# Two pairs of units of a pooling stage by seven quarter products

**Profiler page.** One profiled execution on the slowest core, in us unless ns is written; L12 is line 12 of the kernel. 1 busy time (PEld: TensorE's weight loads), 2 busy tenths in 40 slices (PEclk: granted clock), 3 DMA queues, 4 the chain that ended last, 5 costly groups with the idle time before them and its releaser, 6 DMA issues.

```text
span 1363.1 us, 24457 instructions
## 1 busy us (share of the span) xinstructions
PE 1345.3 (99%) x9730; PEld 1148.8 (84%) x9730; DVE 829.3 (61%) x1069; ACT 703.0 (52%) x1236; POOL 812.4 (60%) x601
## 2 busy tenths in 40 slices
PE   9999999999999999999999999999999999999998
PEld 7888787778899898988888887788888878999987
DVE  5135465465556887885545947344279857777732
ACT  4245566463457566665322578466473525445543
POOL 7643333563366876766655647854268856666782
PEclk9999999999999999999999999999999999999999
DMA  6332221221231223233333212200023222323232
GB/s 228 124 124 77 78 77 47 96 91 62 74 143 31 94 93 109 91 111 106 110 108 108 94 63 93 78 4 3 19 78 124 94 92 94 108 98 104 101 100 77
DMA packets 34517, 122.94 MB, mean 90 GB/s; under 512 B 3824, under 2 KB 4336, under 8 KB 34288
## 3 DMA queue, kind: packets, MB, share of 16 engines
q1 hardware_dynamic: 33696, 119.31, 25.8%
q10 hardware_dynamic: 720, 2.20, 0.5%
HBM read 119.40 MB, written 2.10 MB: 89 GB/s over the span
## 4 chain that ended last, share of the span: by engine, by line
PE 89%; DVE 4%; POOL 2%; ACT 2%; issue 1%; DMA 1%; SPq 0%; ACTq 0%; DVEq 0%; POOLq 0%
PE ps L625 14%; PE ps L627 14%; PE ps L626 14%; PE ps L1516 3%; PE ps L1518 3%; PE ps L1517 3%; PE ps L1027 2%; PE ps L1029 2%; PE ps L1028 2%; PE ps L1584 1%; PE ps L1585 1%; PE ps L1586 1%; PE ps L752 1%; PE ps L777 1%; PE ps L765 1%; PE ps L981 1%
## 5 line engine op out<-in xcount | busy, mean ns | idle before, releaser
L2391 POOL TENSOR_TENSOR w_lo<-stage,w_hi 128x512 fp32r<-128x512 f32 x346 | 512.0, 1505 | 331.0 <-ACT w_hi L1615 325.8
L1615 ACT ACTIVATE w_hi<-stage 128x512 fp32r<-128x512 f32 x312 | 178.9, 623 | 114.7 <-DMA stage<-w 99.4
L625 PE MATMUL ps<-x_hi,w_lo 128*128 128x512 f32 x536 | 213.1, 398 | 0.0
L626 PE MATMUL ps<-x_lo,w_hi 128*128 128x512 f32 x536 | 208.9, 390 | 0.0
L627 PE MATMUL ps<-x_hi,w_hi 128*128 128x512 f32 x536 | 208.8, 390 | 0.0
L625 PEld LDWEIGHTS ps<-x_hi,w_lo 128*128 128x128 f32 x536 | 100.7, 188 | 23.9 <-issue 2.6
L627 PEld LDWEIGHTS ps<-x_hi,w_hi 128*128 128x128 f32 x536 | 100.6, 188 | 21.4
L626 PEld LDWEIGHTS ps<-x_lo,w_hi 128*128 128x128 f32 x536 | 100.7, 188 | 20.7 <-issue 1.0
L2594 POOL TENSOR_TENSOR w_lo<-stage,w_hi 128x512 fp32r<-128x512 f32 x44 | 75.3, 1741 | 54.3 <-DVE s_val L3386 54.3
L2447 POOL TENSOR_TENSOR w_lo<-stage,w_hi 128x512 fp32r<-128x512 f32 x32 | 55.3, 1760 | 34.2 <-DVE us_val L2991 34.2
L2698 DVE TENSOR_TENSOR_SCAN ps<-ps,self_one 128x512 f32<-128x512 f32 (+1 forms) x64 | 49.3, 817 | 26.2 <-ACT ps L1677 26.2
(11 more groups left out here) (557 smaller groups left out, 3836.0 us busy)
## 6 DMA issues: line engine op xcount, KB each, us to landing
stage<-w SPq DMA_DIRECT2D x210, 512.0 KB, 3.5
extra_stage<-w SPq DMA_DIRECT2D x6, 512.0 KB, 5.3
H<-xT SPq DMA_DIRECT2D x3, 512.0 KB, 8.5
mem<-memT SPq DMA_DIRECT2D x2, 512.0 KB, 10.5
pool_n<-pool_count ACTq DMA_DIRECT2D x1, 1024.0 KB, 5.6
outT<-outs SPq DMA_DIRECT2D x4, 256.0 KB, 2.0
outT<-outs SPq DMA_DIRECT2D x2, 384.0 KB, 2.7
stage<-w SPq DMA_DIRECT2D x2, 256.0 KB, 3.4
```

The costliest lines, as they stand in the source:

```text
L625: pe.matmul(out, wl, hi(k), start=first, stop=False)
L626: pe.matmul(out, wh, lo(k), start=False, stop=False)
L1615: act.activation(unit_hi(b)[:, cols], unit_stage(b)[:, cols], ACT.Copy).then_inc(whi_made, 1)
L2391: pool.tensor_tensor(unit_lo(b)[:, cols], unit_stage(b)[:, cols], unit_hi(b)[:, cols].bitcast(F32), ALU.subtract).then_inc(wlo_made, 1)
```

**Old kernel.**

- median of 3 runs: 1365.02 us (1364.02 to 1366.1)
- the profiled execution's own time: 1364.83 us
- its span in the trace: 1363.1 us
- TensorE matmul (PE): 1345.3 us, 99% of the span, 9730 matmuls
- TensorE weight load (PEld): 1148.8 us, 84%
- VectorE (DVE): 829.3 us, 61%
- GpSimd (POOL): 812.4 us, 60%
- ScalarE (ACT): 703.0 us, 52%
- granted TensorE clock: 0.999 of full speed

**Task.**

```python
h = rms_norm(x, pre_norm_w)
p = h @ w_in                                   # 1024 -> 4096 + 2176 columns + the gates
p_rwkv, p_conv, p_pool, p_gate = jnp.split(p, [...], axis=-1)

def pool_branch(p_pool, pool_w, pool_scale):
    u, z = jnp.split(p_pool, 2, axis=-1)       # 512 columns each
    ug = u.reshape(bsz, slen, 4, 128)
    csum = jnp.cumsum(ug, axis=1)
    for gi, win in enumerate((2, 4, 8, 16)):
        cg = csum[:, :, gi]
        prev = jnp.pad(cg, ((0, 0), (win, 0), (0, 0)))[:, :slen]
        outs.append((cg - prev) / jnp.minimum(t, win)[None, :, None] - ug[:, :, gi])
    pooled = jnp.stack(outs, axis=2)
    mixed = jnp.einsum('bsgc,gcd->bsgd', pooled, pool_w).reshape(bsz, slen, 512)
    return (mixed * pool_scale) * jax.nn.silu(z)

ys = jnp.stack([y_a, y_b, y_c], axis=0)
proj = jnp.einsum('nbsc,ncd->nbsd', ys, w_branch)
gates = jax.nn.sigmoid(p_gate.reshape(bsz, slen, 3, 1024))
merged = jnp.einsum('bsnd,nbsd->bsd', gates, proj)
```

**Patch.** The second and the fourth pair of the pooling stage are made by seven quarter products, with the sums of `x` that the gates use already; the routine for the feed-forward's pairs is made general and called for them. VectorE gets the four sums and three low parts of each such pair and two additions of a last quarter product; those of the first pair are put between the last operations of the last convolution tile. ScalarE's list of the stage is written anew, with the copies of accumulators; GpSimd's low parts of these units wait for the sums. The mixing product of the fourth pair moves from between the first two gate units to behind the second one. In the excerpt, lines that only renumber semaphores are left out.

```diff
+POOL_SEVENTHS = (1, 3)
...
+        pool_e = at("pool_e", [P, HS], 109.5)
...
+        ALL_SEVENTHS = SEVENTHS + len(POOL_SEVENTHS)
+        POOL_S = (0, 1, 3)
...
-            def up_pair(p):
-
-                n, b = UP_SEVENTHS.index(p), U0["up"] + 2 * p
+            def seven_products(n, b, t_his, t_los, s_his, s_los):
+
                 left, right = slice(0, UNIT // 2), slice(UNIT // 2, UNIT)
                 hi0, lo0, hi1, lo1 = (t[:, (b + d) % RING, :] for d in range(2) for t in (w_hi, w_lo))
                 B11, B21, B22 = ([t[:, QB * r:QB * r + QB, HALF[c]] for t in (x_hi, x_lo)] for r, c in ((0, 0), (1, 0), (1, 1)))
-                T1, T2, T3, T4 = ([ut_hi[j][:], ut_lo[j][:]] for j in range(4))
-                pe.wait_ge(ff_conv, UP_BANKS + 2 * p - 2)
+                T1, T2, T3, T4 = ([t_his[j][:], t_los[j][:]] for j in range(4))
                 pe.wait_ge(wlo_made, 2 * b + 1)
                 up_seventh(UX0, hi0[:, left], lo0[:, left], *B11, start=True).then_inc(st_done_s, 1)
-                if n == 0:
-                    pe.wait_ge(t_lo_s, 4)
+                pe.wait_ge(t_lo_s, 4 if n < SEVENTHS else 8)
                 pe.wait_ge(st_lo_s, 3 * n + 1)
-                up_seventh(UE, us_hi[0][:], us_lo[0][:], *T1, start=True).then_inc(st_done_s, 1)
+                up_seventh(UE, s_his[0][:], s_los[0][:], *T1, start=True).then_inc(st_done_s, 1)
                 pe.wait_ge(st_lo_s, 3 * n + 2)
                 pe.wait_ge(st_copy_s, 4 * n + 1)
-                up_seventh(UX1, us_hi[1][:], us_lo[1][:], *T2).then_inc(st_done_s, 1)
+                up_seventh(UX1, s_his[1][:], s_los[1][:], *T2).then_inc(st_done_s, 1)
                 pe.wait_ge(wlo_made, 2 * b + 2)
                 up_seventh(UX0, hi0[:, right], lo0[:, right], *B21)
                 pe.wait_ge(wlo_made, 2 * b + 4)
                 pe.wait_ge(st_copy_s, 4 * n + 2)
                 up_seventh(UY0, hi1[:, left], lo1[:, left], *T3).then_inc(st_done_s, 1)
                 pe.wait_ge(st_lo_s, 3 * n + 3)
-                up_seventh(UX1, us_hi[2][:], us_lo[2][:], *B22).then_inc(unit_done, 1)
+                up_seventh(UX1, s_his[2][:], s_los[2][:], *B22).then_inc(unit_done, 1)
                 pe.wait_ge(st_copy_s, 4 * n + 3)
                 up_seventh(UY0, hi1[:, right], lo1[:, right], *T4).then_inc(unit_done, 1)
+
+            def up_pair(p):
+                pe.wait_ge(ff_conv, UP_BANKS + 2 * p - 2)
+                seven_products(UP_SEVENTHS.index(p), U0["up"] + 2 * p, ut_hi, ut_lo, us_hi, us_lo)
...
             for j in range(CA):
-                for c in range(2):
-                    b = U0["pool"] + 2 * j + c
-                    pe.wait_ge(evac, EV0["pool"] + 2 * j + c + CREDIT - 1)
-                    product(ps[:, b % 2, :], b, b % RING, x_rows, x_rows_lo)
+                b = U0["pool"] + 2 * j
+                if j in POOL_SEVENTHS:
+                    n = POOL_SEVENTHS.index(j)
+                    if n:
+                        pe.wait_ge(evac, EV0["pool"] + 2 * POOL_SEVENTHS[0] + 2 + CREDIT)
+                    seven_products(SEVENTHS + n, b, t_hi, t_lo, [s_hi[k] for k in POOL_S], [s_lo[k] for k in POOL_S])
+                else:
+                    for c in range(2):
+                        pe.wait_ge(evac, EV0["pool"] + (2 if j else c - 1) + CREDIT)
+                        product(ps[:, (b + c) % 2, :], b + c, (b + c) % RING, x_rows, x_rows_lo)
                 if j:
                     mix(j - 1)
...
             def gate_units(b):
 
+                pe.wait_ge(evac, EV0["pool"] + 2 * POOL_SEVENTHS[1] + CREDIT)
                 for d in range(2):
-                    pe.wait_ge(evac, EV0["branch"] + d + CREDIT - 1)
                     product(ps[:, b % 2 if d == 0 else 1 - b % 2, :], b + d, (b + d) % RING, x_rows, x_rows_lo)
-                    if d == 0:
-                        mix(CA - 1)
+                mix(CA - 1)
+                pe.wait_ge(evac, EV0["branch"] + CREDIT)
...
-            for j in range(CA):
-                if j == 1:
-                    act.wait_ge(cv_lo_s, CA)
-                if j >= 2:
-                    act.wait_ge(pl_lo_s, j - 1)
-                for c in range(2):
-                    b = U0["pool"] + 2 * j + c
-                    split_hi(b + 2)
-                    if j == 0 and c == 1:
-                        conv_hi(CA - 1)
-                    if c == 0:
-                        take(cb[:, j % 2, 0, :], b % 2, b + CREDIT + 1)
-                    else:
-                        act.wait_ge(unit_done, b + CREDIT + 1)
-                        act.activation(sg[:, j % 2, :], ps[:, b % 2, :], ACT.Silu).then_inc(evac, 1)
-                if j:
-                    pool_hi(j - 1)
-
             def pair_hi(u, part):
 
                 slot, cols = u % RING, slice(part * UNIT // 2, (part + 1) * UNIT // 2)
                 act.wait_ge(landed[slot], 16 * (u // RING + 1 - len([v for v in EXTRA if v % RING == slot])))
                 act.activation(w_hi[:, slot, cols], stage[:, slot, cols], ACT.Copy).then_inc(whi_made, 1)
 
+            def pool_sum_hi(i, n):
+                act.wait_ge(st_sum_s, 4 * (SEVENTHS + i) + (1, 3, 4)[n])
+                act.activation(s_hi[POOL_S[n]][:], s_val[POOL_S[n]][:], ACT.Copy).then_inc(st_hi_s, 1)
+
+            def pool_third_hi(i, u):
+                act.wait_ge(st_sum_s, 4 * (SEVENTHS + i) + 2)
+                pair_hi(u, 0)
+
+            def pool_copy(i, n):
+
+                to, of = ((UX1, UX0), (UY0, UX1), (UY1, UY0), (None, UE))[n]
+                act.wait_ge(st_done_s, 4 * (SEVENTHS + i) + (1, 3, 4, 2)[n])
+                act.activation(pool_e[:] if n == 3 else quarter[:, to, :], quarter[:, of, :], ACT.Copy).then_inc(st_copy_s, 1)
+
+            def pool_row(j, c):
+                if j in POOL_SEVENTHS:
+                    first = (UX0, UY0)[c] * HS
+                    return flat[:, first:first + SEQ]
+                return ps[:, (U0["pool"] + c) % 2, :]
+
+            def pool_u(j):
+                if j in POOL_SEVENTHS:
+                    act.wait_ge(us_add, 2 * (SEVENTHS + POOL_SEVENTHS.index(j)) + 2)
+                act.wait_ge(unit_done, U0["pool"] + 2 * j + CREDIT + 1)
+                act.activation(cb[:, j % 2, 0, :], pool_row(j, 0), ACT.Copy).then_inc(evac, 1)
+
+            def pool_z(j):
+                act.wait_ge(unit_done, U0["pool"] + 2 * j + CREDIT + 2)
+                act.activation(sg[:, j % 2, :], pool_row(j, 1), ACT.Silu).then_inc(evac, 1)
+
+            def beside_plain_pool(j, taken):
+
+                i, b = POOL_SEVENTHS.index(j + 1), U0["pool"] + 2 * j + 2
+                pair_hi(b, 0)
+                pair_hi(b, 1)
+                if taken is not None:
+                    pool_hi(taken)
+                    act.wait_ge(pl_lo_s, taken + 1)
+                pool_u(j)
+                pair_hi(b + 1, 1)
+                pool_sum_hi(i, 0)
+                pool_sum_hi(i, 1)
+                pool_third_hi(i, b + 1)
+                pool_sum_hi(i, 2)
+                pool_z(j)
+
+            def beside_seven_pool(j, between):
+
+                i, b = POOL_SEVENTHS.index(j), U0["pool"] + 2 * j
+                pool_copy(i, 0)
+                split_hi(b + 2)
+                between()
+                pool_copy(i, 1)
+                split_hi(b + 3)
+                pool_copy(i, 2)
+                pool_copy(i, 3)
+
+            beside_plain_pool(0, None)
+            beside_seven_pool(1, lambda: conv_hi(CA - 1))
+            act.wait_ge(cv_lo_s, CA)
+            pool_u(1)
+            pool_z(1)
+            beside_plain_pool(2, 0)
+            beside_seven_pool(3, lambda: pool_hi(1))
+            act.wait_ge(pl_lo_s, 2)
+            pool_u(3)
+            pool_z(3)
+            pool_hi(2)
...
                         split_hi(b + 2)
-                        pool_hi(CA - 1)
                 pair_hi(b + 3, 0)
                 pair_hi(b + 4, 1)
                 sum_hi(0, 1)
                 sum_hi(1, 1)
+                pool_hi(CA - 1)
                 pair_hi(b + 3, 1)
                 sum_hi(2, 1)
                 third_hi(b + 4, 1)
...
+            def seven_lo(n, b):
+
+                for m, (d, part, after) in enumerate(((0, 0, 3), (0, 1, 4), (1, 1, 1), (1, 0, 2))):
+                    pool.wait_ge(st_sum_s, 4 * n + after)
+                    slot, cols = (b + d) % RING, slice(part * UNIT // 2, (part + 1) * UNIT // 2)
+                    pool.wait_ge(whi_made, 2 * b + m + 1)
+                    pool.tensor_tensor(w_lo[:, slot, cols], stage[:, slot, cols], w_hi[:, slot, cols].bitcast(F32),
+                                       ALU.subtract).then_inc(wlo_made, 1)
+
+            for j in range(15):
                 split_lo(U0["conv"] + AHEAD + j)
                 if j >= 6 and j % 4 == 2:
                     conv_lo((j - 6) // 4)
                 if j == 8:
                     pool.wait_ge(gn_hi_s, 1)
```

(150 more changed lines are left out.)

**Predicted.** TensorE, busy 99% of the span, was taken as the bound. Terms -1.1 (columns) - 0.4 (gap) + 2.2 + 0.5 + 0.3 (waits) = +1.5 us on 1365.0 gave 1366.5 us, range 1363.4 to 1369.0.

**Outcome.** New time over old: 1.0037, so close to no change.

The changed kernel took 1369.95 us (median of 6 runs, 1368.04 to 1370.91) against 1364.92 us before (6 runs, 1364.02 to 1366.1): a ratio of 1.0037 with a 95% interval of 1.0027 to 1.0047. It is slower by 5.0 us, outside the range that was given. The profiled execution's span grew from 1363.1 to 1367.6 us; TensorE's busy share fell from 99% to 98%, VectorE's busy time rose from 829.3 to 851.4 us.

A forecast was written before the change was run, and what follows sets the result against it.

The forecast's parts named there:

- the second pair's sums have more room, but its pooling lies behind them: 0.3 us: Second new pair on VectorE: sums have more room, but the pooling queued behind them adds 0.3 us.
- that slow rate: VectorE while GpSimd works: about 1.7 us an operation, not 0.69; applied to the first new pair's sums and low parts.
- the 0.54 us a pair that was forecast: TensorE's saved columns: 10.88 us for a plain pair against 10.34 for seven products; two pairs give back 1.1 us.
- The 10.34 us that stood for seven products: TensorE's time for seven quarter products, taken from 1136.77 to 1147.11 us in the profile before.
- The first pair's wait for its second low part: First new pair: VectorE ends it at 1088.8 us, TensorE wants it at 1086.6, a wait of 2.2 us.
- the fourth sum: First new pair on VectorE: slowed while GpSimd works, about 1.7 us an operation; put at 1083.7 us.
- The first mixing product waited 1.20 us for 0.5: Behind the first new pair: first pooling ends later, against a pair ending near 1096.2 us, adding 0.5 us.
- The gap of 0.36 us ahead of the gates: TensorE's one gap between pooling and gates: may close, as the last mixing product now stands ahead; counted as -0.4 us.
- The sentence on how the time might end slower: Second pair meets the same VectorE queue, both mixing products wait 1 to 2 us for pooling: 1369 us; slower 0.28.

**Why the prediction was wrong.**

The forecast was 1366.5 us, no measurable difference, with a range up to 1369.0; measured were 1369.95 us against 1364.92, a loss of 5.0 us (0.37%). Its frame held: TensorE is the bound, the change gives little back, and new waits on VectorE decide. The sizes failed, and one term was not there.

**The main cause.** TensorE stands still ahead of the third mixing product (the small product on the third group's pooled columns, in TensorE's list behind the fourth pair) until VectorE has ended the third pooling: 2.79 us idle in the trace, 2.95 us by the spacing of the starts. Then it runs at half clock for some 3 us, which costs 1.62 us (19.86 us from that product to the gates' first seven products, and 18.24 with the wait filled by idle matmuls). Together 4.6 of the 5.0 us; all other terms come to 0.5 us. Three runs show it. With GpSimd's low parts of two gate units cut short, so that the pooling was done in time, the loss was gone (0.15 us). With TensorE kept at work by idle matmuls through the same wait, the mixing product came no earlier but 1.8 us were back. With the mixing product moved some 3.4 us later in TensorE's list, 3.4 of the 5.0 us were back, and a wait of 1.45 us for the next pooling took its place. One trace was taken of each kernel, and it was the changed kernel's only stretch at half clock; that the clock falls in every execution isn't shown.

**The step that failed: "the second pair's sums have more room, but its pooling lies behind them: 0.3 us".** The sums did have room: TensorE waited for none of that pair's weights. But the wait for the pooling was put at 0.3 us without a working, and measured 2.95 us. Before, the pooling ended 10.2 us ahead of its mixing product (1107.91 to 1118.12). After, it starts 10.05 us later (1111.77 for 1101.72). Of these, 8.4 us are the four sums, three low parts and one product that VectorE does first (from 1103.34 us); 1.1 us pass because ScalarE takes `u` that much later (1102.19 for 1101.09), and the rest because the first sum waits for a high part from ScalarE. That alone uses up nearly all the spare time: with 6.2 us of its own the pooling would have ended at 1118.0, some 0.3 us before TensorE was free for the mixing product. But it takes 9.4 us, not 6.2, because GpSimd works beside all of it but the last operation: VectorE's full-width operations with both inputs in SBUF take 1.74 us beside GpSimd and 0.69 us without, and its copies of two columns 1.15 us and 0.17 to 0.21. With GpSimd's low parts beside it cut short the pooling took 5.6 us. The work ahead of it counts too: with VectorE's three low parts cut to eight columns it started 2.7 us sooner, TensorE's wait fell to 1.17 us, and 3.0 of the 5.0 us were back. The prediction had that slow rate in its rows and used it for the first pair; for the second it did not walk through VectorE's list at all.

The Trainium skill (SBUF — State Buffer, "SBUF: two separate sides") says that a VectorE operation in a two-port mode, or with two SBUF inputs, and a GpSimd operation take a shared pair of ports under a lock held for a whole instruction. This trace agrees for two SBUF inputs: 1.74 us beside GpSimd for 0.69, while the operation that reads PSUM and one SBUF tile took 0.74 us at 1111.11 us with GpSimd at work, and 0.74 us in the kernel before without it. The small copies have one SBUF input; that they are slowed is measured, but whether they run in a two-port mode no run here shows.

**The term that was missing: the clock.** The prediction counted a wait as its own length. Behind the idle time of 2.79 us the granted clock was 0.50, the 1.2 GHz level, and it was back at 1.00 by 1125.2 us. Behind idle times of 1.04 us in the same run, and of 1.17 and 1.45 us in two of the others, it stayed at 1.00. That the wait itself does it, and not the loads that run then, follows from the run with idle matmuls in the wait: loads at 205 to 215 GB/s, clock 1.00. The Trainium skill (TensorE: Matmul & The Clock Gate, "What's actually happening") names these two rates of the clock and says that it falls with TensorE's own idleness; the 0.50 and 1.00 here agree, and values between them, as 0.62 and 0.75, are of stretches that hold both.

**The other terms.** The columns gave more than the 0.54 us a pair that was forecast: 0.86 us, from 11.79 to 10.93 us between two mixing products where nothing waited. The 10.34 us that stood for seven products held some 0.26 us of the gates' own small hitches, since 84 matmuls 0.12 us apart are 10.08 us. The first pair's wait for its second low part was 0.97 us for 2.2: the fourth sum, which the forecast put beside GpSimd at 1.7 us, took 0.69 us, since GpSimd's first low part was just beginning. The first mixing product waited 1.20 us for 0.5: its pooling ended at 1095.43 us, within the 1094.3 to 1097.2 of the forecast and with all three of its wide operations at the slow rate, but TensorE was done with the pair at 1094.28 us and not at 1096.2. The gap of 0.36 us ahead of the gates closed, and a new one of 0.18 us opened within their seven products.

The sentence on how the time might end slower (the second pair meets the same queue, both mixing products wait 1 to 2 us, 1369 us) named the mechanism, though not the clock: the two mixing products waited 1.20 and 2.95 us. The fault was to hold it for unlikely (0.28 for slower) and to end the range there.

**What to carry to other kernels.**

Where an engine that bounds the kernel is fed through another one's list, work through that list for every place to which work is added, with each operation at the rate that it has beside what runs then; a consumer with 10 us to spare can lose all of it to a queue of 8 us plus its own slowing. An idle time of the bounding engine can cost more than its length: look at the granted clock behind it, and move the waiting instruction behind other work or shorten the wait before judging the arithmetic that was saved. A change that can win 0.1% at most isn't worth much if a single wait of 3 us, with the half clock behind it, costs three times as much.

**What the runs showed of the hardware.**

- An idle time of TensorE of 2.79 us in the middle of dense work halved its granted clock for some 3 us and cost 1.62 us more (one trace); idle times of 1.04 to 1.45 us left it at 1.00 (three traces).
- Beside GpSimd, VectorE's copy of two columns took 1.15 us for 0.17 to 0.21, and two of three subtractions of eight columns 1.08 and 1.24 us for 0.15, so that a chain of doubling sums, with its small copies, went from 5.6 to 9.4 us (10.5 us where it lay beside GpSimd from end to end).
